# RWKV-7 chunks: triangular inverse on 32x32 blocks, Gram products on four 64x64 array tiles, V and u stacked on 128 rows, stages laid out anew

**Profile.** How to read it: one execution, slowest core, us unless ns; L and a number is a source line. 1 busy time by engine, 2 the same in 40 slices (tenths; PEclk the granted TensorE clock), 3 DMA queues, 4 the chain that set the end, 5 groups by cost and what they waited for, 6 DMA issues and landing times. The chain is left out here.

```text
span 1277.7 us, 33367 instructions
## 1 busy us (share of the span) xinstructions
PE 1201.1 (94%) x14384; PEld 1097.6 (86%) x14384; DVE 707.9 (55%) x1077; ACT 412.3 (32%) x773; POOL 422.6 (33%) x299
## 2 busy tenths in 40 slices
PE   6999998998999989988989999999999999999996
PEld 6998997776777767656779999999999999999995
DVE  6467897355555554585582224257777777760002
ACT  5142331433333323323532122343434333332110
POOL 3343354011101110110153323645555555464340
PEclk9999998999999999999989999999999999999997
DMA  5232244989798789789712212312222222322211
GB/s 216 100 101 69 67 135 180 402 333 366 281 380 329 288 330 374 263 295 405 263 51 83 83 34 100 116 62 83 83 83 83 83 83 83 102 84 76 91 59 75
DMA packets 57254, 216.32 MB, mean 169 GB/s; under 512 B 6609, under 2 KB 6994, under 8 KB 56338
## 3 DMA queue, kind: packets, MB, share of 16 engines
q1 hardware_dynamic: 57106, 214.17, 46.0%
HBM read 207.78 MB, written 6.37 MB: 168 GB/s over the span
## 5 line engine op out<-in xcount | busy, mean ns | idle before, releaser
L692 PE MATMUL ps<-buffer_at 128*128 128x288 f32 (+2 forms) x5760 | 777.1, 297 | 6.2 <-DVE buffer_at L2247 5.3
L692 PEld LDWEIGHTS ps<-buffer_at 128*128 128x128 f32 x5760 | 770.6, 190 | 13.0 <-POOL buffer_at L1605 6.9
L1605 POOL TENSOR_TENSOR buffer_at<-buffer_at 128x1024 fp32r<-128x1024 f32 (+1 forms) x118 | 313.4, 2661 | 401.6 <-ACT buffer_at L1301 401.0
L1301 ACT ACTIVATE buffer_at<-buffer_at 128x1024 fp32r<-128x1024 f32 (+1 forms) x118 | 129.1, 1099 | 360.7 <-PE ps L692 267.0
L1657 POOL TENSOR_TENSOR buffer_at<-buffer_at 128x256 f32<-128x256 f32 x45 | 40.3, 925 | 318.7 <-DVE buffer_at L1900 318.7
L2000 DVE TENSOR_REDUCE buffer_at<-ps 128x1 f32<-128x256 f32 (+1 forms) x68 | 28.0, 411 | 101.2 <-PE ps L1062 100.9
L1095 PE MATMUL ps<-buffer_at 128*32 128x128 f32 x2048 | 72.4, 280 | 8.6 <-issue 5.5
L2304 DVE SCALAR_TENSOR_TENSOR buffer_at<-buffer_at 128x592 f32<-128x592 f32 x44 | 70.8, 1610 | 15.3 <-ACT buffer_at L1579 15.3
L1062 PE MATMUL ps<-buffer_at 128*32 128x256 f32 x1024 | 69.1, 384 | 2.0 <-issue 2.0
L1095 PEld LDWEIGHTS ps<-buffer_at 128*32 128x32 f32 x2048 | 53.5, 111 | 18.2 <-issue 11.3
L2336 DVE TENSOR_TENSOR buffer_at<-buffer_at,ps 128x576 f32<-128x576 f32 x8 | 6.0, 755 | 112.6 <-PE ps L692 112.6
(11 more groups left out here) (257 smaller groups left out, 1325.3 us busy)
## 6 DMA issues: line engine op xcount, KB each, us to landing
buffer_at<-in_kvcache SPq DMA_DIRECT2D x256, 512.0 KB, 6.1
buffer_at<-in_w_up SPq DMA_DIRECT2D x44, 512.0 KB, 3.5
buffer_at<-in_w_in SPq DMA_DIRECT2D x42, 512.0 KB, 3.5
buffer_at<-in_w_down SPq DMA_DIRECT2D x16, 704.0 KB, 4.1
buffer_at<-in_w_br SPq DMA_DIRECT2D x8, 512.0 KB, 3.5
buffer_at<-in_w_o SPq DMA_DIRECT2D x8, 512.0 KB, 4.0
buffer_at<-in_xin SPq DMA_DIRECT2D x4, 576.0 KB, 6.8
buffer_at<-in_xin SPq DMA_DIRECT2D x1, 2304.0 KB, 10.3
```

Of the source, the lines that this page charges most:

```text
L692: ins = e.matmul(out, lhs, rhs[:, cols], start=(start and i == 0), stop=(stop and i == 2))
L1301: e.activation(hi[:, :, :], raw, ACT.Copy).then_inc(w_hi, 1)
L1605: e.tensor_tensor(lo[:, :, :], raw, hi[:, :, :], ALU.subtract).then_inc(w_lo, 1)
```

**Timings so far.**

| | before |
|---|---|
| median of 3 runs | 1285.17 us (1283.04 to 1290.05) |
| span of the profiled execution | 1277.7 us |
| TensorE matmul busy | 1201.1 us, 94%, 14384 instructions |
| VectorE busy | 707.9 us, 55%, 1077 instructions |
| ScalarE busy | 412.3 us, 32%, 773 instructions |
| GpSimd busy | 422.6 us, 33%, 299 instructions |
| DMA | 216.32 MB, mean 169 GB/s |

**Reference program.**

```python
    def step(S, inp):
        r_t, w_t, k_t, v_t, a_t, b_t = inp
        sa = jnp.einsum('bhij,bhj->bhi', S, a_t)
        S = S * w_t[:, :, None, :] + sa[..., None] * b_t[:, :, None, :] + v_t[..., None] * k_t[:, :, None, :]
        return S, jnp.einsum('bhij,bhj->bhi', S, r_t)

    tm = lambda t: jnp.swapaxes(t, 0, 1)
    s_fin, y = lax.scan(step, s0.astype(f32), (tm(r), tm(decay), tm(k), tm(v), tm(-kk), tm(kk * a)))
```

**Change tried.**

- The inverse is built on the two 32x32 diagonal blocks of each head (four levels in the prompt, two in the sample chunk), with 32x32x32 products for 16 blocks; `across_x` and `across_d` add the block between them at the end, and VectorE puts the whole together in `tu`.
- `grams` takes K and BE against AL and R side by side (128 columns), for both halves and both outputs, on all four 64x64 array tiles. `block_grams` computes AL x BE and BE x AL for the diagonal blocks only.
- V and u of a head lie in one tile of 128 rows (`kv`), so one product with 128 rows gives the output's two terms, and one the state's. State times R goes to a bank of its own and VectorE adds it.
- The masks of the levels that GpSimd applied (L1657) are applied by VectorE too.
- ScalarE copies K, BE, V after their transposition.
- A prompt chunk has 14 stages and the sample chunk 19, instead of 17 and 21; `weight_of` has new figures, and `layout` paces prompt attention and chunk stages earlier against the steps.

The core of the diff follows. Removed lines of functions that are shown above are left out.

```diff
--- before.py
+++ after.py
@@ -40,13 +40,14 @@
 OPS = 24
 UNITS = 16
 SAMPLE_POS = 7
-CHUNK_STAGES = 17
-SAMPLE_STAGES = 21
+CHUNK_STAGES = 14
+SAMPLE_STAGES = 19
 STAGES = CHUNK_STAGES * (SEQ // 64) + SAMPLE_STAGES
 IN_ORDER = [8, 9, 10, 11, 24, 16, 17, 18, 19, 25, 12, 13, 14, 15, 20, 21, 22, 23] + list(range(8))
...
-    put("mp0", np.concatenate([t < s, s < t], 1))
-    put("mp1", np.concatenate([s < t, s <= t], 1))
-    put("ms0", np.concatenate([(t < s) & same, (s < t) & same], 1))
-    put("ms1", np.concatenate([(s < t) & same, (s <= t) & same], 1))
+    put("mp", np.concatenate([s <= t, s < t], 1))
+    put("ms", np.concatenate([(s <= t) & same, (s < t) & same], 1))
+    s = (p % B)[:, None]
+    t = np.arange(B)[None, :]
+    put("eye2", np.concatenate([s == t, s == t], 1))
     lv = []
-    for l in range(LEVELS):
+    for l in range(LEVELS - 1):
         m = 1 << l
         low = (s // (2 * m) == t // (2 * m)) & ((s // m) % 2 == 1) & ((t // m) % 2 == 0)
         up = (s // (2 * m) == t // (2 * m)) & ((t // m) % 2 == 1) & ((s // m) % 2 == 0)
         lv += [up] if l else [low, up]
     put("lvl", np.concatenate(lv, 1))
+    put("upper", np.broadcast_to((p % C < B)[:, None] == (np.arange(8)[None, :] == 0), (P, 8)))
     put("spread", (p[:, None] % 32) == 16 * (f[None, :] // 64))
     b = np.arange(DB)
     put("colm", np.broadcast_to((np.arange(64)[None, :] // DT == b[:, None])[None], (P, DB, 64)))
@@ -204,10 +205,10 @@
 
     c, k = stage_of(n)
     if k < 4:
-        return 11, 15 if k == 3 else 2
+        return ((10, 3), (5, 10), (12, 7), (6, 7))[k]
     if c is None:
-        return (7, 7) if k in (4, 6) else (13, 11) if k < 8 else (16, 9) if k < 12 else (7, 7) if k == 12 else (17, 10) if k < 17 else (21, 12)
-    return ((7, 7), (13, 11))[k % 2] if k < 14 else ((8, 6), (5, 6), (22, 10))[k - 14]
+        return (3, 6) if k == 4 else (6, 7) if k == 5 else (13, 9) if k < 10 else (7, 7) if k == 10 else (13, 10) if k < 15 else (12, 12)
+    return ((12, 4) if k == 4 else (3, 6)) if k in (4, 6, 8, 10) else (6, 7) if k < 12 else ((5, 8), (15, 10))[k - 12]
 
 
...
-                if part % 2 and a < 3 * UNITS and (i, part) not in unit_at and unit_free <= now + 5 and 48 * a <= 3 * UNITS * (i + 1):
+                if part % 2 and a < 3 * UNITS and (i, part) not in unit_at and unit_free <= now + 5 and 36 * a <= 3 * UNITS * (i + 1):
-                elif n < STAGES and (i, part) not in chunk_at and chunk_free <= now + (5 if last_unit is None else 8) and now + weight_of(n)[0] / 2 <= 40 + 16.5 * (4 * i + part + 1):
+                elif n < STAGES and (i, part) not in chunk_at and chunk_free <= now + (5 if last_unit is None else 8) and now + weight_of(n)[0] / 2 <= 40 + 13.2 * (4 * i + part + 1):
...
-        tt = view(39808, 2, HP, C)
-        amt = view(40320, LEVELS - 1, HP, C)
-        xx = view(41600, HP, C)
-        ww = view(41856, HP, C)
-        uu = view(42112, HP, C)
+        gm = view(37760, 2, HP, 2 * C)
+        kv = view(38784, 2, 2 * HP, C)
+        tt = view(39808, 2, HP, B)
+        amt = view(40064, LEVELS - 2, HP, B)
+        xx = view(40576, HP, B)
+        tu = view(40704, HP, C)
+        ww = view(40960, HP, C)
         pr = view(42880, 2, SEQ)
         prT = [view(a, 4, P) for a in (12800, 43904)]
         BASE = 44784
...
+                for h in range(2):
+                    yield hp, h, side[h], side[1 - h]
+
+        def block_heads():
+
+            for hp in range(HP):
+                for h in range(2):
+                    for b in range(2):
+                        at_ = C * (1 - h) + B * b
+                        yield hp, h, b, slice(at_, at_ + B)
 
 
...
 
...
+            def block_grams(n):
 
                 c = chunk_of(n)
...
+                sA, sB = AL[:, :, cols_of(c)], BE[:, :, cols_of(c)]
+                e.wait_ge(st_ready, n + 1 - (n > SAMPLE_POS))
+                for kind, (lhs, rhs) in enumerate(((sA, sB), (sB, sA))):
+                    for hp, h, b, q in block_heads():
+                        at_ = 8 * B + kind * HP * B + hp * B
+                        i = e.matmul(ps[q, 2, at_:at_ + B], lhs[side[h], hp, b * B:(b + 1) * B], rhs[side[h], hp, b * B:(b + 1) * B],
                                      start=True, stop=True)
                 i.then_inc(ch_g, 1)
 
+            def grams(n):
+
+                c = chunk_of(n)
+                sK, sB = K[:, :, cols_of(c)], BE[:, :, cols_of(c)]
+                if n == 0:
+                    e.wait_ge(pr_done, 1)
+                elif n == SAMPLE_POS + 1:
+                    e.wait_ge(ss_st, HP)
+                else:
+                    e.wait_ge(ch_ye, n - (n > SAMPLE_POS))
+                for hp in range(HP):
+                    for h in range(2):
+                        r = side[h]
+                        for lhs, q in ((sK, side[h]), (sB, side[1 - h])):
+                            i = e.matmul(ps[q, h, 2 * C * hp:2 * C * (hp + 1)], lhs[r, hp, :], rw[r, hp:hp + 13:12, cols_of(c)],
+                                         start=True, stop=True)
+                i.then_inc(ch_g, 1)
+
+            def turned(n):
+
+                c = chunk_of(n)
+                sK, sV, sB = (a[:, :, cols_of(c)] for a in (K, V, BE))
+                e.wait_ge(ch_ev, n + 1)
+                for hp in range(HP):
+                    for lhs, at_, other in ((sK, 0, 0), (sB, 0, 1), (sV, HP * C, 0)):
+                        for h in range(2):
+                            r, q = side[h], side[h ^ other]
+                            i = e.matmul(ps[q, h, at_ + hp * C:at_ + (hp + 1) * C], lhs[r, hp, :], ident[r, r], start=True, stop=True)
+                i.then_inc(ch_g, 1)
+
 
             def level_x(c, l):
...
                 e.wait_ge(ch_te, versions(c) + (l + 1))
...
+                for hp, h, b, q in block_heads():
+                    i = e.matmul(ps[q, 2, (8 + hp) * B:(9 + hp) * B], amt[q, l, hp, :], tt[q, 0, hp, :], start=True, stop=True)
                 i.then_inc(ch_x, 1)
 
             def level_d(c, l):
                 e.wait_ge(ch_xe, products(c) + (l + 1))
...
+                for hp, h, b, q in block_heads():
+                    e.matmul(ps[q, 2, hp * B:(hp + 1) * B], tt[q, 1, hp, :], xx[q, hp, :], start=True, stop=True)
+                for hp, h, b, q in block_heads():
+                    i = e.matmul(ps[q, 2, (HP + hp) * B:(HP + hp + 1) * B], xx[q, hp, :], tt[q, 1, hp, :], start=True, stop=True)
+                i.then_inc(ch_d, 1)
+
+            def across_x(c):
+
+
+                e.wait_ge(ch_te, versions(c) + LEVELS - 1)
+                for hp, h, b, q in block_heads():
+                    if b == 0:
+                        below = slice(q.start + B, q.stop + B)
+                        i = e.matmul(ps[below, 2, (8 + hp) * B:(9 + hp) * B], gm[q, h, hp, C + B:2 * C], tt[q, 0, hp, :], start=True, stop=True)
+                i.then_inc(ch_x, 1)
+
+            def across_d(c):
+
+                e.wait_ge(ch_xe, products(c) + LEVELS - 1)
+                for hp, h, b, q in block_heads():
+                    low_ = slice(q.start + B * (1 - b), q.stop + B * (1 - b))
+                    lhs = ident[low_, low_] if b else xx[low_, hp, :]
+                    i = e.matmul(ps[q, 2, hp * B:(hp + 1) * B], lhs, tt[low_, 1, hp, :], start=True, stop=True)
                 i.then_inc(ch_d, 1)
 
 
             def chunk_w(c):
                 e.wait_ge(st_ready, c + 1)
+                e.wait_ge(ch_kv, number(c) + 1)
                 sA = AL[:, :, cols_of(c)]
                 for a in range(2):
                     cols = slice(a * C, (a + 1) * C)
                     for b in range(2):
...
+                        for h in range(2):
+                            e.matmul(ps[side[1 - h], b, cols], sA[side[h], 2 * a + b, :], st[side[h], 2 * a + b, :], start=True, stop=False)
                     for b in range(2):
...
+                        for h in range(2):
+                            i = e.matmul(ps[side[1 - h], b, cols], gm[side[h], h, 2 * a + b, C:2 * C], kv[side[h], h, HP + 2 * a + b, :],
+                                         start=False, stop=True)
                 i.then_inc(ch_w, 1)
 
             def chunk_u(c):
                 e.wait_ge(ch_we, c + 1)
                 e.wait_ge(ch_te, versions(c) + LEVELS)
...
+                for hp, h, r, q in heads():
+                    i = e.matmul(ps[q, 2, hp * C:(hp + 1) * C], tu[q, hp, :], ww[q, hp, :], start=True, stop=True)
                 i.then_inc(ch_u, 1)
 
             def chunk_y(c):
+                sR = R[:, :, cols_of(c)]
+                for hp, h, r, q in heads():
+                    e.matmul(ps[r, 0, hp * C:(hp + 1) * C], st[r, hp, :], sR[r, hp, :], start=True, stop=True)
                 e.wait_ge(ch_ue, c + 1)
...
+                for hp, h, r, q in heads():
+                    i = e.matmul(ps[r, 1, hp * C:(hp + 1) * C], kv[:, h, HP + hp, :], gm[:, h, hp, 0:C], start=True, stop=True)
+                i.then_inc(ch_y, 1)
```

(150 more changed lines are left out.)

98 lines of the change are left out of this document (21 added, 77 removed).

**After the run.** Change in run time: +5.4%.

| | before | after |
|---|---|---|
| median | 1285.03 us (1283.04 to 1290.05) | 1354.81 us (1346.84 to 1358.08) |
| span of the profiled execution | 1277.7 us | 1352.7 us |
| PE busy, matmul records | 1201.1 us, 14384 | 1199.5 us, 15872 |
| stretch of the 68 attention steps | 428.9 us | 503.3 us |

The ratio is 1.054, 95% interval 1.051 to 1.057: slower by about 70 us. The stretch from the first to the last matmul of the cache steps starts at 209 and 210 us and is followed by 640.0 and 639.4 us; its 74.4 us are the whole difference. Engines that were busy less (PE no more in total, VectorE 707.9 to 674.8 us, GpSimd 422.6 to 383.3 us) did not help.

What follows compares the result with a forecast made beforehand. TensorE's instruction time was taken to set the pace between sample attention steps, cache loads close behind. Saving 5.5 us a chunk gave 47 us with the sample chunk, 40 us kept after some comes back: 1245 us, range 1215 to 1277.

Steps and rivals of the forecast that it cites:

- The saved work: TensorE's chunk products between sample attention steps: near 18 us a chunk falls to 12.4, saving 47 us with the sample chunk.
- The named way to the other side: Chunk products: small instructions cost 21 ns or more whatever their columns, 480 take 10 us; kernel 1295 us; slower given 0.08.
- some comes back: Attention steps: the loads' limit and less filler between steps return part of the 47 us saved, leaving 40 us.
- the loads' ceiling: Cache loads during the attention steps: at most near 375 GB/s, so 134 MB take 358 us against about 400 now.
- the exposed chain of reduction, exponential and transposition: Attention steps: less filler between them exposes this chain's time; no size of its own given.

**Why the prediction was wrong.**

The prediction was 1245 us, 40 us faster; measured were 1354.8 us against 1285.0, 70 us slower.

**The main cause.** TensorE ran out of instructions. They arrive in blocks of 256, some 127 matmuls with their weight loads, over the same 16 DMA engines as the paged cache, and the dense batches of 32x32 products use a block up before the next is there. Idle time with no releaser, mostly in the middle of batches, went from 15 to 67 us in the stretch of the attention steps, in the new kernel always at the end of a block and 1.2 to 1.6 us after the next one's packet had landed. The time at half clock in this stretch went from 14 to 137 us, which cost another 51 us. Halving the bytes of the cache loads took the new kernel from 1354.8 to 1289.2 us and the old one only from 1282.8 to 1265.9, and the next block then landed 2.6 us after the start of the one in use instead of 4.1 (medians, new kernel); halving the number of instructions in the levels, with loads and stages as they were, took the new one to 1302.0 us, although TensorE's work rose; adding bursts of small products to the old kernel, 38 us more work, made it 108 us slower, 1390.6 us, with 63 us of idle time without a releaser, 60 of them at block ends.

**The saved work: right, and more than forecast.** The sum put 20 us on a chunk before, 18 with the overlap of batches taken off, and 12.4 after; it kept 5.5 us a chunk, 47 us in all, with an estimated 12 ns for an instruction of 32 columns. The trace shows 8.4 ns within a batch, and 54 us less work at full clock (379 to 325 us). The levels went from 84.6 to 55.5 us of busy time with 62% more instructions, and the step across the two blocks added 8.9 us.

**The named way to the other side: wrong in its mechanism.** It said that a small instruction costs 21 ns or more whatever its columns. On a 32x32 tile it costs 8.4 ns. The kernel did get slower, for the opposite reason: the instructions were so cheap that they outran their supply. Only a 64x64 tile showed such a floor, in a variant of the new kernel: 32 columns took the time of 64, 30 ns an instruction.

**The step that failed: "some comes back", 7 us.** It took 7 us off the 47 for what would come back, counted for that the loads' ceiling and the exposed chain of reduction, exponential and transposition, and stopped there. It named the exposed chain rightly and sized it too small: waits for ScalarE and VectorE rose from 28 to 53 us. That price came with a plain saving too: the old kernel with 39 us of its level work left out, and nothing else changed, gained 22 us, since these waits rose to 50 us. The cache loads' ceiling was not what bound: the share of the DMA engines fell from 0.84 to 0.80 in the window from 380 to 440 us. What the loads did was to delay the instructions. Neither their supply nor the clock was a term of the sum; both were put at nothing, without a reason, and they cost 51 us each.

**What could have been read before.** The old trace had 16 gaps of 0.4 us or more without a releaser in 429 us, 13 of them at block ends, several in a row exactly 127 matmuls apart, and these 13 made 11 us together. The group of the Gram products named "issue" ahead of it, 2.5 us. The 2.4 us ahead of the levels' first stage were something else: they lie off the block ends and stayed when the bytes of the loads were halved. A change that raises the matmuls from 8351 to 9839 in this stretch, in denser batches, had to be priced against the gaps at the block ends.

**The clock, in part open.** Small tiles alone don't hold it down: with half the cache bytes it was 1.00 from 380 to 440 us, with 1508 matmuls. More waits alone don't either: the old kernel with less work had 63 us of idle time and 14 us at half clock, as before. Gaps do bring it down: with fewer bytes to wait behind, half-clock time in the new kernel fell from 137 to 51 us, and bursts raised it in the old one from 14 to 55 us. But the new stages with fewer level instructions and half the bytes had 3 us of gaps, 62 us of idle time in all, and still 68 us at half clock; one of its falls came after narrow batches separated by short waits. Whether the narrow products or their spacing is to blame wasn't separated. In the kernels with fewer level products the weights of these products were zeros, and whether the values bear on the clock wasn't tried either.

**What is left with fewer gaps.** With half the bytes in both, the new kernel is still 23 us slower (1289.2 against 1265.9 us): 45 us less work, against 22 us more gaps, 28 us more waits and 18 us more clock loss. So the supply of instructions is the larger part of the loss. With the instructions of the levels halved too, 3 us of gaps were left in the new kernel, TensorE had 9 us more work (339 against 330 us), and it took 1282.8 us, still 17 us more than the old one with half the bytes. The parts of the change (the blocks of the inverse, the stacked V and u, the masks on VectorE, the new places of the stages) weren't measured one by one.

**What to carry to other kernels.**

Price a split into more and smaller matmuls by the rate at which it uses instructions, in its densest microseconds, against what else the DMA engines carry there; idle time with "issue" in the middle of a batch, at equal counts of instructions, is the sign, and it shows in the kernel before the change. Where TensorE only fills the time between links of a chain on other engines, saved work comes back partly as waits (39 us saved gave 22 us here), and the clock must be read beside the busy time.

**What the runs showed of the hardware.**

- TensorE's instructions land in packets of 16384 bytes, 256 instructions; beside cache loads of about 300 GB/s it stood still for up to 4.8 us at a block's end, and once for 5.5 us with half the bytes. Each such gap in the new kernel ended 1.2 to 1.6 us after a packet had landed.
- Small products on four 32x32 tiles took 8.4 ns an instruction, two of which make a float32 product of 32 columns; a batch of 16 on 64x64 tiles with 32 columns took 0.49 us from its start to the next one's, 30 ns each, as with 64 columns.
